# Two token blocks of a product, taken in turns at every matmul instead of one after the other

## The chip, the cores and the metric

The kernel runs on one core of a Trainium2 chip. The metric is device time in microseconds (us), the median over several executions.

## The reference, cut to what matters

One layer of a hybrid encoder for 1024 prompt tokens and 32 sample tokens, 1056 in all: windowed attention and a gated linear recurrence, each with its output projection, a gated merge of the two, and then three large products:

```python
x = x + (g_a * attn_branch + g_b * lru_branch) @ w_o            # 1024 x 1024
gate, up = jnp.split(rms_norm(x, ffn_norm) @ w_gate_up, 2, -1)  # 1024 x 5632
x = x + (jax.nn.silu(gate) * up) @ w_down                       # 2816 x 1024
```

The change touches only these three.

## The kernel before

**Number format.** Every operand of a large product is split into a high part in fp32r and a low part, the rest, also in fp32r. A product is then three matmuls a chunk of 128 rows: high weights by high activations, high weights by low activations, low weights by high activations. In the last three products these are `(wsh, xh)`, `(wsh, xl)`, `(wsl, xh)`.

**Stages.** For the first 924 us TensorE works on the projections, the recurrence and the attention, with matmuls of 352 or 256 token columns. From there on, which is the part that the change touches, the kernel computes `w_o`, `w_gate_up` and `w_down` in 38 "pairs" (`N_PAIRS`): 4 pairs of output blocks for `w_o` (phase 0), 22 for `w_gate_up` (phase 1, one for each pair of gate and up blocks), and 12 for `w_down` (phases 2, 3 and 4, with 4 pairs each, over 4, 4 and 3 chunk groups of the hidden rows). Each pair is a 2 by 2 block product in the form of Strassen and Winograd: seven products (`PRODUCTS`, r = 0 to 6) of sums of weight quarters and sums of activation quarters, in place of eight. A product is 4 chunks (3 in phase 4) by 3 matmuls by 2 token blocks. A token block, n = 0 or 1, is `QB` = 264 columns, and has a PSUM bank of its own: `BANKS = ((0, 1), (4, 5), (2, 3), (6, 7), (0, 1), (4, 5), (6, 7))`, read as product r, block n. Products 4, 5 and 6 thus use the banks of products 0, 1 and 3 again.

**Who does what in a pair.** SyncE's queue loads the pair's weights (`load_pair`, L1729) and, outside phase 1, the residual or partial sum into `res`, a part of `ev` (L1812 loads, L1810 stores what the pair before left there, and L1811 waits until it landed). GpSimd makes the weight sums (L458) and the low weights (L462), ScalarE the high weights (L1151) in four slots that turn, one slot a product, and it copies product 0 out of PSUM (L1187). VectorE combines the others: after product 2 it makes `u2` and `u4` for each block (L1603, L1608), adds them to the residual (L1615), and then adds products 3 to 6 from PSUM (L1629 in phase 1, L1639 in phase 0, L1641 in phases 2 to 4). In phase 1 ScalarE takes product 4 through Silu (L1197). In phase 0 ScalarE also squares the new rows (L1175) and VectorE sums the squares (L1591).

**What TensorE waits for.** Before a product it waits for the low weights (`wlo_done`), in the first pair of a phase also for the low activations, and for each block for its bank: product r of the pair for the reads in the pair before (r under 4), or for `s1_done`, `u4_done`, `c22_done` of the same pair (r = 4, 5, 6). `c22_done` counts VectorE's additions of product 3, `c21_done` those of product 6. The last matmul of each block counts up `mm_done`, for which the readers wait. Between two phases VectorE, ScalarE and GpSimd prepare the next activations (`x_sum` L1574, `x_high` L1167, `part_low` L1552 and L468).

Of the kernel before, what the change touches and what calls it, by code (L numbers as in the profile page):

```python
# [141 lines left out]
QB = HALF // 2  # L142
# [14 lines left out]
BANKS = ((0, 1), (4, 5), (2, 3), (6, 7), (0, 1), (4, 5), (6, 7))  # L157
# [3 lines left out]
def phase_of(p):  # L161
    return max(t for t in range(PHASES) if PHASE_FIRST[t] <= p)


def chunks_of(t):
    return KQ if t < 2 else DOWN_ROWS[t - 2]


def nth_low(lows, t, k):

    return sum(len(lows[u]) for u in range(t)) + lows[t].index(k) + 1
# [17 lines left out]
def build(nc, small_in, x_in, cs_in, w_in, kc_in, vc_in, y_out, kp_out, vp_out, ks_out, vs_out, tail_out):  # L189
# [15 lines left out]
    with ctx:  # L205
# [3 lines left out]
        def sem(name):  # L209
            return ctx.enter_context(nc.semaphore(name))  # L210
# [66 lines left out]
        wsh, wsl = [None] * SLOTS, [None] * SLOTS  # L277
# [10 lines left out]
        xh, xl = [], []  # L288
# [8 lines left out]
        bank = [ctx.enter_context(nc.psum_tensor(f"bank{i}", [P, 512], f32)) for i in range(8)]  # L297
# [79 lines left out]
        mm_done, xsum_done, xhi_done = sem("product_done"), sem("x_sums"), sem("x_part_high")  # L377
# [110 lines left out]
        def _(pe):  # L488
            plan = Plan(job_done, unit_done)

            def mm(*args, **kw):
                return nc.tensor.matmul(*args, **kw)  # L492
# [104 lines left out]
            for t in range(9):  # L597
# [4 lines left out]
                out, c0 = bank[job.bank][:, 0:KVH * HD], min(t * P, T - P)  # L602
                for k in range(KC):
                    if t == 0 and k % 2 == 0:
                        weights(k // 4, k % 4 // 2)
                    w, x = slice(k % 4 * 256, k % 4 * 256 + 256), slice(c0, c0 + P)
                    mm(out, acth[:, k, x], wh[:, k // 4, w], start=k == 0, stop=False)
                    mm(out, acth[:, k, x], wl[:, k // 4, w], start=False, stop=False)
                    i = mm(out, actl[:, k, x], wh[:, k // 4, w], start=False, stop=k == KC - 1)
# [144 lines left out]
            def pair(p):  # L754
                t = phase_of(p)
                for r in range(PRODUCTS):
                    g = PRODUCTS * p + r
                    pe.wait_ge(wlo_done, g + 1)
                    if p == PHASE_FIRST[t]:
                        if r in POOL_LOWS[t]:  # L760
                            pe.wait_ge(plow_done, nth_low(POOL_LOWS, t, r))
                        else:
                            pe.wait_ge(dlow_done, nth_low(DVE_LOWS, t, r))
                    for n in range(2):
                        q = 2 * p + n
                        if p and r < 4:
                            pe.wait_ge((c11_done, c12_done, u2_done, c21_done)[r], q - 1)
                        elif r >= 4:
                            pe.wait_ge((s1_done, u4_done, c22_done)[r - 4], q + 1)
                        if p == PAIR_F0 and r in (1, 2):  # L770
                            pe.wait_ge(std2_done, (2, 0)[r - 1] + n + 1)
                        out, x = bank[BANKS[r][n]][:, 0:QB], slice(n * QB, (n + 1) * QB)
                        parts = [(a, b, k) for k in range(chunks_of(t)) for a, b in ((wsh, xh), (wsh, xl), (wsl, xh))]
                        for j, (a, b, k) in enumerate(parts):
                            i = mm(out, a[g % SLOTS][:, k * P:(k + 1) * P], b[r][:, k, x], start=j == 0 and r < 4,
                                   stop=j == len(parts) - 1, skip_group_check=True)
                        i.then_inc(mm_done, 1)

            def sumsq2():
                pe.wait_ge(ssum_done, 8 * PAIRS_O)  # L780
# [8 lines left out]
            for p in range(N_PAIRS):  # L789
                if p == PAIR_F0:  # L790
                    sumsq2()
                pair(p)
# [1162 lines left out]
```

## Time and profile before

| what | value |
|---|---|
| median of 3 runs | 1815.48 us (1814.91 to 1818.31) |
| profiled execution | 1816.8 us, of which the span is 1815.0 us |
| TensorE busy (matmuls) | 1665.1 us, 92% |
| VectorE busy | 1076.7 us, 59% |
| ScalarE busy | 605.4 us, 33% |
| GpSimd busy | 994.8 us, 55% |

The span is the time from the first to the last instruction of the profiled execution; 1.8 us of its own time lie outside it. Matmuls are pipelined, so the duration of a single one in the profile (290 ns) is much longer than the distance between the starts of two.

### The profile page before, as it was taken

To read this page: it belongs to the slowest core of one execution; us is meant where nothing else is said; L and a number is where in the kernel's file an instruction comes from. 1 tells how busy PE (TensorE), PEld (TensorE's weight loads), DVE (VectorE), ACT (ScalarE), POOL (GpSimd) and SP (SyncE) were. 2 spreads that over 40 slices of the span, in tenths; PEclk is the share of its full clock that TensorE was granted. 3 is DMA by queue.
4 is the path that set the end of the run, shared out by engine and by line. 5 is a ranking of instruction groups with operands and counts; after the bars stand their busy time and mean duration, and the time that the engine had idled before them with its cause. 6 is when DMAs were issued, how large, how long until landed. Compare 5 with 4: busy or idle time off the path is not lost. (4 is left out here: it accounts for less than half of the span.)

```text
span 1815.0 us, 31108 instructions
## 1 busy us (share of the span) xinstructions
PE 1665.1 (92%) x11472; PEld 1597.2 (88%) x11472; DVE 1076.7 (59%) x1769; ACT 605.4 (33%) x1336; POOL 994.8 (55%) x727
## 2 busy tenths in 40 slices
PE   6999999899999999999868759999999997987979
PEld 4999999899998988888758659999999997987978
DVE  5677584459236886868796883333333338565565
ACT  4353335112124342434323333333333334223332
POOL 4756555242322212221548558777777777858775
PEclk9999999899999999999979879999999998998989
DMA  4111112121321312132504302222242221533634
GB/s 155 47 47 59 58 46 69 43 86 60 103 95 60 79 33 72 30 79 85 207 25 143 117 1 94 83 72 94 72 175 75 76 89 49 213 142 106 222 108 161
DMA packets 64081, 164.81 MB, mean 91 GB/s; under 512 B 14336, under 2 KB 22720, under 8 KB 63312
## 3 DMA queue, kind: packets, MB, share of 16 engines
q1 hardware_dynamic: 45504, 143.99, 23.0%
q10 hardware_dynamic: 18448, 19.11, 3.6%
q8 instruction: 80, 1.31, 0.3%
q14 instruction: 49, 0.40, 0.1%
HBM read 122.71 MB, written 40.63 MB: 90 GB/s over the span
## 5 line engine op out<-in xcount | busy, mean ns | idle before, releaser
L492 PE MATMUL bank<-xh,wsh 128*128 128x264 f32 x2072 | 606.7, 293 | 94.1 <-issue 35.1
L492 PE MATMUL bank<-xh,wsl 128*128 128x264 f32 x2072 | 601.6, 290 | 0.0
L492 PE MATMUL bank<-xl,wsh 128*128 128x264 f32 x2072 | 601.3, 290 | 0.0
L492 PEld LDWEIGHTS bank<-xh,wsh 128*128 128x128 f32 x2072 | 404.1, 195 | 100.5 <-issue 82.0
L492 PEld LDWEIGHTS bank<-xl,wsh 128*128 128x128 f32 x2072 | 404.3, 195 | 0.0
L492 PEld LDWEIGHTS bank<-xh,wsl 128*128 128x128 f32 x2072 | 404.1, 195 | 0.0
L411 POOL TENSOR_SCALAR wh<-wraw 128x512 fp32r<-128x512 f32 x136 | 109.4, 804 | 511.8 <-PE bank L492 500.4
L492 PE MATMUL bank<-acth,wh 128*128 128x352 f32 x1008 | 337.3, 335 | 12.2 <-issue 5.7
L492 PE MATMUL bank<-acth,wl 128*128 128x352 f32 x1008 | 327.3, 325 | 0.0
L492 PE MATMUL bank<-actl,wh 128*128 128x352 f32 x1008 | 326.5, 324 | 0.0
L462 POOL TENSOR_TENSOR wsl<-praw,wsh 128x512 fp32r<-128x512 f32 (+1 forms) x152 | 222.1, 1461 | 134.8 <-ACT wsh L1151 134.7
L413 POOL TENSOR_TENSOR wl<-wraw,wh 128x512 fp32r<-128x512 f32 x136 | 202.8, 1491 | 19.4
L492 PEld LDWEIGHTS bank<-acth,wh 128*128 128x128 f32 x1008 | 190.8, 189 | 17.8 <-issue 12.4
L462 POOL TENSOR_TENSOR wsl<-wsum,wsh 128x512 fp32r<-128x512 f32 (+1 forms) x114 | 156.5, 1372 | 89.9 <-ACT wsh L1151 89.8
L492 PEld LDWEIGHTS bank<-actl,wh 128*128 128x128 f32 x1008 | 191.5, 190 | 3.3
L492 PEld LDWEIGHTS bank<-acth,wl 128*128 128x128 f32 x1008 | 190.8, 189 | 0.3
L1151 ACT ACTIVATE wsh<-praw 128x512 fp32r<-128x512 f32 (+1 forms) x152 | 93.8, 617 | 214.5 <-PE bank L492 187.6
L1629 DVE TENSOR_TENSOR ev<-bank,ev 128x264 f32<-128x264 f32 x132 | 56.6, 432 | 175.1 <-PE bank L492 175.1
L1603 DVE SCALAR_TENSOR_TENSOR ev<-bank,ev 128x264 f32<-128x264 f32 x76 | 32.7, 431 | 157.0 <-PE bank L492 157.0
L1151 ACT ACTIVATE wsh<-wsum 128x512 fp32r<-128x512 f32 (+1 forms) x114 | 70.0, 614 | 128.2 <-PE bank L492 89.9
L1167 ACT ACTIVATE xh<-acc 128x2112 fp32r<-128x2112 f32 (+1 forms) x35 | 65.4, 1872 | 81.0 <-DVE acc L1574 72.0
L468 POOL TENSOR_TENSOR xl<-acc,xh 128x2112 fp32r<-128x2112 f32 (+1 forms) x13 | 67.6, 5200 | 36.5 <-ACT xh L1167 36.5
(161 smaller groups left out, 2772.1 us busy)
## 6 DMA issues: line engine op xcount, KB each, us to landing
wraw<-in_weights SPq DMA_DIRECT2D x68, 512.0 KB, 3.5
praw<-in_weights SPq DMA_DIRECT2D x34, 1024.0 KB, 5.0
ev<-x_scratch SPq DMA_DIRECT2D x12, 1056.0 KB, 4.9
h_scratch<-ev SPq DMA_DIRECT2D x44, 264.0 KB, 2.1
acc<-h_scratch SPq DMA_DIRECT2D x4, 2112.0 KB, 12.8
x_scratch<-ev SPq DMA_DIRECT2D x8, 1056.0 KB, 4.1
mb_scratch<-acc ACTq DMA_DIRECT2D x8, 528.0 KB, 2.7
ta_scratch<-tg ACTq DMA_DIRECT2D x24, 176.0 KB, 1.9
```

The lines of the kernel that those rows point to most:

```text
L411: nc.gpsimd.tensor_scalar(wh[:, u, c], wraw[:, u, c], 1.0, 0.0, ALU.mult, ALU.add).then_inc(split_done, 1)
L413: nc.gpsimd.tensor_tensor(wl[:, u, c], wraw[:, u, c], wh[:, u, c].bitcast(f32), ALU.subtract)\
L462: nc.gpsimd.tensor_tensor(w_slot(wsl, p, r), w_part(p, r), w_slot(wsh, p, r).bitcast(f32), ALU.subtract)\
L468: nc.gpsimd.tensor_tensor(xl[k][:, 0:n, :], x_part(t, k), xh[k][:, 0:n, :].bitcast(f32), ALU.subtract)\
L492: return nc.tensor.matmul(*args, **kw)
L1151: f(w_slot(wsh, p, r), w_part(p, r), ACT.Copy).then_inc(whi_done, 1)
L1167: f(xh[k][:, 0:n, :], x_part(t, k), ACT.Copy).then_inc(xhi_done, 1)
L1603: stt(u2(par, n), bank[BANKS[2][n]][:, 0:QB], 0.5 if t == 0 else 1.0, u2(par, n), ALU.mult, ALU.add)\
L1629: V.tensor_tensor(dst, ps, (u4(par, n), None, u2(par, n), u2(par, n))[r - 3], ALU.add)\
```

## The change

In a product the loop over the two blocks moves inside the loop over the matmuls. Before, the 12 matmuls of block 0 run, then the 12 of block 1. After, each step of the sequence is given first for block 0 and then for block 1, with the same slice of the same weights. All waits for both banks now stand ahead of the product's first matmul in the program (each is carried by the instructions that follow it), and the last two matmuls of the product count up `mm_done`, block 0's first.

```diff
                         if p == PAIR_F0 and r in (1, 2):
                             pe.wait_ge(std2_done, (2, 0)[r - 1] + n + 1)
-                        out, x = bank[BANKS[r][n]][:, 0:QB], slice(n * QB, (n + 1) * QB)
-                        parts = [(a, b, k) for k in range(chunks_of(t)) for a, b in ((wsh, xh), (wsh, xl), (wsl, xh))]
-                        for j, (a, b, k) in enumerate(parts):
+                    parts = [(a, b, k) for k in range(chunks_of(t)) for a, b in ((wsh, xh), (wsh, xl), (wsl, xh))]
+                    for j, (a, b, k) in enumerate(parts):
+                        for n in range(2):
+                            out, x = bank[BANKS[r][n]][:, 0:QB], slice(n * QB, (n + 1) * QB)
                             i = mm(out, a[g % SLOTS][:, k * P:(k + 1) * P], b[r][:, k, x], start=j == 0 and r < 4,
                                    stop=j == len(parts) - 1, skip_group_check=True)
-                        i.then_inc(mm_done, 1)
+                            if j == len(parts) - 1:
+                                i.then_inc(mm_done, 1)
```

## Rows read from the trace of the kernel before

**Rows 1.** Span and mean granted TensorE clock.

```profile
core 0: 1815.0 us, clock 0.962
```

**Rows 2.** The page's costliest groups, the TensorE rows of the pairs: busy, mean ns.

```profile
L492 PE MATMUL bank<-xh,wsh 128*128 128x264 f32 x2072 | 606.7, 293 | 94.1 <-issue 35.1
L492 PE MATMUL bank<-xh,wsl 128*128 128x264 f32 x2072 | 601.6, 290 | 0.0
...
L492 PEld LDWEIGHTS bank<-xh,wsh 128*128 128x128 f32 x2072 | 404.1, 195 | 100.5 <-issue 82.0
L492 PEld LDWEIGHTS bank<-xl,wsh 128*128 128x128 f32 x2072 | 404.3, 195 | 0.0
```

**Rows 3.** Busy time by stretch, TensorE alone: width, busy (count), clock, DMA share, GB/s.

```profile
227.37:244.47 17.10, 17.10 (x109) 1.00 0.20 61
254.08:288.26 34.18, 34.18 (x217) 1.00 0.15 46
291.28:302.72 11.44, 11.44 (x73) 1.00 0.30 92
288.42:291.12 2.70, 2.70 (x19) 1.00 0.00 0
302.88:305.61 2.73, 2.73 (x19) 1.00 0.00 0
1092.00:1499.60 407.60, 407.60 (x3361) 1.00 0.25 90
```

**Rows 4.** Waits of TensorE from 1560 us on: total, times, longest.

```profile
PE bank L492 <- DVE ev L1641: 20.4, 8, 4.6
PE bank L492 <- POOL wsl L462: 10.0, 4, 3.6
```

**Rows 5.** VectorE in order of time, phase 1, pair 9 and the start of pair 10.

```profile
1201.88 0.43 DVE L1608 SCALAR_TENSOR_TENSOR ev<-bank,ev 128x264 f32<-128x264 f32 x1
1202.87 0.43 DVE L1603 SCALAR_TENSOR_TENSOR ev<-bank,ev 128x264 f32<-128x264 f32 x1 [0.56 <-PE bank L492]
1203.34 0.43 DVE L1608 SCALAR_TENSOR_TENSOR ev<-bank,ev 128x264 f32<-128x264 f32 x1
1204.32 0.43 DVE L1629 TENSOR_TENSOR ev<-bank,ev 128x264 f32<-128x264 f32 x1 [0.55 <-PE bank L492]
1205.78 0.43 DVE L1629 TENSOR_TENSOR ev<-bank,ev 128x264 f32<-128x264 f32 x1 [1.03 <-PE bank L492]
```

**Rows 6.** The chain that ended last, pieces in order of time, phases 2 and 4.

```profile
1582.36 0.45 DVE ev L1641
...
1602.79 0.43 DVE ev L1641
...
1603.35 1.66 PE bank L492 x6
...
1763.89 0.45 DVE ev L1641
...
1764.35 4.07 DMA out_y<-ev
...
1768.43 4.94 DMA ev<-x_scratch
...
1773.40 1.55 DVE ev L1615 x2
...
1777.69 0.43 DVE ev L1641
...
1778.25 2.45 PE bank L492 x18
1780.70 0.02 issue
1780.73 0.44 DVE ev L1641
...
1793.56 0.43 DVE ev L1641
...
1794.13 17.90 PE bank L492 x144
1812.02 0.02 issue
1812.05 0.43 DVE ev L1641
```

**Rows 7.** VectorE in order of time, phase 4.

```profile
1777.69 2.46 DVE L1641 TENSOR_TENSOR ev<-bank,ev 128x264 f32<-128x264 f32 x7
1780.73 0.43 DVE L1641 TENSOR_TENSOR ev<-bank,ev 128x264 f32<-128x264 f32 x1 [0.58 <-PE bank L492]
```

**Rows 8.** VectorE in order of time, end of phase 0.

```profile
1026.98 0.43 DVE L1639 SCALAR_TENSOR_TENSOR acc<-bank,ev 128x264 f32<-128x264 f32 x1 [0.21 <-PE bank L492]
1027.33 3.69 DVE L1591 TENSOR_TENSOR ssum<-ssum,x1sq 128x264 f32<-128x264 f32 x4
```

## The prediction

> **What bounds the kernel now.** I read the clock and the span first: 1815.0 us at a mean granted clock of 0.962 [rows 1], so TensorE runs nearly all the time at the higher of its two levels (2.4 GHz). Then the page's groups: the matmuls of the pairs are the largest, three kinds of 2072 each, 6216 in all [rows 2]. Then their pace. In the stretch of phase 1 from 1092 to 1499.6 us TensorE is busy for the whole width, 3361 records in 407.60 us [rows 3]; the count has one matmul more than the starts in the stretch (it was under way already), so the distance is 407.60 / 3360 = 121.3 ns. A product of 24 matmuls is 2.91 us, half a product 1.46 us. Over phase 1 nothing else than this pace matters. Last I read the waits and the chain. From 1560 us on, in phases 2 to 4, TensorE waits 8 times, 20.4 us, for VectorE's additions L1641 and 4 times, 10.0 us, for GpSimd's low weights [rows 4]. So there are two things that the change can touch: the distance between matmuls, worth 6.2 us for each nanosecond (6216 x 1 ns), and the hand-overs of PSUM banks in the places where TensorE or VectorE is on the chain.
>
> **What it removes or adds in instructions.** Nothing. The same 6216 matmuls run, with the same operands, counts and waits; only their order within a product changes. The question is whether the new neighbours are cheaper.
>
> *Weights.* Each slice is now given to two neighbouring matmuls, and if one load served both, 3108 or more loads would go. But the order before has such neighbours already: `(wsh, xh)` and `(wsh, xl)` of a chunk use the same slice one after the other, and there are 2072 loads for the first and 2072 for the second [rows 2]. Nobody merges them, so I take 0. The Trainium skill (TensorE: Matmul & The Clock Gate, section "Step-by-step: what each phase is for") says that weights typically stay put across many matmuls and that the separate load instruction lets one load serve several. That rule speaks for this change; here the counts of loads contradict it for neighbours with the same slice. By the rule the sum would be that of rival A below; by the row it is 0.
>
> *Banks.* Now the bank changes at every matmul, before at every 12th (9th in phase 4). The kernel's earlier stages have the same instruction at other rates, all with 352 columns. Dense stretches change bank every 24th matmul: 216 starts from 254.08 to 288.26 are 34.18 / 215 = 159.0 ns, 72 starts from 291.28 to 302.72 are 11.44 / 71 = 161.1 ns. With a change every 6th, 108 starts in 17.10 us are 17.10 / 107 = 159.8 ns. With a change every 3rd, 18 starts in 2.70 and in 2.73 us are 2.70 / 17 = 158.8 and 2.73 / 17 = 160.6 ns [rows 3]. (The counts in the rows are one higher, for the matmul already under way.) So from every 24th to every 3rd nothing moves outside the scatter of the dense stretches themselves, 159.0 to 161.1. I take 0, and keep half that scatter, 1.1 ns either way, as the bounds for what another order of operands can do: 6216 x 1.1 = 6.8 us down or up. A change at every single matmul occurs nowhere, so this is an extension.
>
> **What moves: block 0's end and block 1's start.** Block 0 used to be complete half a product ahead of block 1, now one matmul (0.12 us) ahead. Block 1's bank is now needed one matmul after the product's start, not half a product.
>
> *Phase 1, no cost.* In pair 9 VectorE adds product 3 at 1204.32 and 1205.78, ending at 1206.21 [rows 5]. A matmul's duration is 0.29 us [rows 2], so product 3's last one starts about 0.3 us before its reader, at 1205.5, and product 6 starts two products later: 1205.5 + 2 x 2.91 = 1211.3, 5.1 us of slack. Likewise `u4` of block 1 ends at 1203.77, product 2's last matmul starts at 1202.87 - 0.3, and product 5 comes at 1202.6 + 5.82 = 1208.4, 4.6 us. The change takes 1.46 - 0.12 = 1.34 us from block 1's slack by its earlier need, and up to 0.7 us more because both blocks' reads stand in one queue. Over 2.5 us remain. So the cover is 2 products of TensorE work; it would have to shrink to half to cost anything. The four weight slots wait for the end of both blocks before and after, and see no change except that ScalarE copies block 0 of product 0 just ahead of the next weights, 0.2 us later at most.
>
> *Where the end of a product is on the chain.* When VectorE is idle, it used to add block 0 during block 1's matmuls, and only block 1's addition lay behind the product's end. Now both lie there. Seven additions in a row take 2.46 us, so one starts (2.46 - 0.43) / 6 = 0.34 us after the other [rows 7]; block 0 is ready 0.12 us ahead. The cost is 0.34 - 0.12 = 0.22 us for each such place. The places: the last pair of phase 0, where the squares and their sum follow (1026.98 and 1027.33 [rows 8]); pair 27 (1582.36), pair 34 (1763.89) and pair 35 (1780.73), whose sum must be stored, the next residual loaded and added before product 6 of the next pair gets its bank; and the very last addition at 1812.05 [rows 6]. Five places, 5 x 0.22 = 1.10 us. Pair 36's own is not on the chain, as 17.90 us of matmuls, 144 in a row, follow without a stop.
>
> *Where a product waits for a bank.* Product 6 of pairs 28, 35 and 36 starts when the addition of product 3, block 0, ends (1602.79, 1777.69, 1793.56 [rows 6]). Block 1's addition used to be hidden behind block 0's matmuls; now the second matmul waits for it: 0.34 - 0.12 = 0.22 us in pairs 35 and 36. In pair 28 TensorE starts slowly: the chain shows 6 matmuls in 1.66 us from 1603.35 on [rows 6], at least twice the usual distance, as on the lower clock level (1.2 GHz). With 0.24 us between them the cost is 0.34 - 0.24 = 0.10 us. Together 0.54 us. The other waits for L1641 (there are 8 [rows 4]) lie at ends of phases, in pairs 29 and 33, where the chain does not run through product 6 but through VectorE's `x_sum` and `part_low`, and to ScalarE and GpSimd for the next phase; the delay there is absorbed. `wlo_done` and the low activations are waited for once for both blocks, before and after.
>
> **The sum.** 0 (weights) + 0 (banks) + 0 (phase 1) + 1.10 + 0.54 = +1.6 us. Against the profiled execution (1816.8 us, span 1815.0) this is 1818.4; that execution lies 1.3 us above the median of the runs, 1815.48. Against the median: 1817.1 us, +0.09%, which a measurement of this kernel cannot tell from none (about 0.2%, 3.6 us, is what it can tell).
>
> **The rivals.**
>
> A. *Faster: each slice loads once for two matmuls, or the alternation lets one matmul's end overlap the next.* 264 columns at 2.4 GHz are 110 ns, and the pace is 121.3, so 11.3 ns are at stake. If the second matmul of each couple lost it, 3108 x 11.3 = 35 us: 1780 us. For it: only the new neighbourhood. Against it: the load counts [rows 2] and the flat pace at bank changes [rows 3]. From 0.6 ns a matmul on it decides (3.6 us). Chance 6%.
>
> B. *The order of operands moves the pace within its scatter.* The dense stretches differ by 2.1 ns without a visible reason, so the mean may settle up to 1.1 ns aside: 1810.3 to 1823.9. Chance 15%, of which 5% land below 0.2%, 8% above, the rest between.
>
> C. *Slower: every hand-over of phases 2 to 4 pays, not only those on today's chain.* The loop store, load, add, bank (4.07 + 4.94 + 1.55 us and two additions with their pauses, 13.8 us from 1763.89 to 1777.69 [rows 6]) leaves TensorE no slack in phase 4 and little in the 4-chunk pairs. If each of the 12 down pairs pays both terms, 12 x 0.44 = 5.3 us come on top of 0.22 for phase 0: 1821.0 us. It decides from 8 pairs on (8 x 0.44 = 3.5). For it: 8 waits in 12 pairs. Against it: half of them are phase ends, in which TensorE waits for others anyway. Chance 15%.
>
> D. *The change does not reach the hardware's order.* The order of matmuls is the program's, so this would need a reordering that no row shows; it would give 1815.5. Chance 2%, inside "same".
>
> **How the numbers follow.** The forecast has 62%, practically all within 0.2%. A 6% (faster), B 15% (5 faster, 2 same, 8 slower), C 15% (1 same, 14 slower), D 2% same. The forecast's own tails put 2 of its 62 into slower. Sum: faster 0.11, same 0.65, slower 0.24. The predicted time is 1817.1. The range takes the ends of B and with them C: 1810.5 to 1824.0; outside remain A and the tails.
>
> **What would show it right or wrong.** In the changed kernel: 2072 loads of each kind; the stretch of phase 1 without a wait at 121.3 ns a matmul (a pair is 20.4 us); in phase 1 VectorE's two additions of a product 0.34 us apart instead of 1.46; in pairs 35 and 36 a pause of about 0.2 us between the first and the second matmul of product 6; and at the end two additions behind the last matmuls. It would be wrong if the pace of phase 1 moved by over 0.6 ns, if the load count fell, or if TensorE's waits for L1641 rose by over 3 us.

## The result

The changed kernel takes 1824.35 us (median of 5 runs, 1820.38 to 1826.56) against 1815.48 us before (5 runs, 1814.22 to 1818.31). The ratio is 1.0046, with a 95% interval from 1.0029 to 1.0063: slower, by 8.9 us between the medians. The predicted time was 1817.1 us and the range 1810.5 to 1824.0; by the ratio, 1.0046 x 1815.48 = 1823.8 us, the time lies just inside that range, by the median of the runs 0.35 us above it. The interval of the ratio reaches from 1820.7 to 1826.9 us. But the likeliest case of the prediction was that no difference could be told (0.65), and what came is slower (0.24).

Span and clock of the profiled execution, to be held against [rows 1]: the clock is the same, so it explains nothing.

```profile
core 0: 1818.6 us, clock 0.963
```

The page's groups after, as in [rows 2]: as many matmuls and as many loads of each kind as before. No load was saved.

```profile
L492 PE MATMUL bank<-xh,wsh 128*128 128x264 f32 x2072 | 437.7, 293 | 96.8 <-issue 34.5
...
L492 PEld LDWEIGHTS bank<-xh,wsh 128*128 128x128 f32 x2072 | 335.9, 196 | 102.6 <-issue 84.2
...
L492 PEld LDWEIGHTS bank<-xl,wsh 128*128 128x128 f32 x2072 | 334.0, 195 | 0.0
```

The busy sum fell from 606.7 to 437.7 us for the same count and the same mean of 293 ns. That is no faster work: a record lasts 0.29 us and the next one starts 0.12 us after it, so two neighbours of one kind overlap, and their common time counts once in the sum. The pace has to be read from starts. For that, busy time by stretch (width, busy, count, clock, DMA share, GB/s), for 18 whole pairs of phase 1 (pairs 6 to 23, 3024 matmuls, without a wait) and then one pair of phase 3. Before:

```profile
1112.36:1479.44 367.08, 367.08 (x3027) 1.00 0.26 91
1671.24:1691.64 20.40, 20.40 (x171) 1.00 0.71 257
```

After:

```profile
1110.09:1480.11 370.02, 370.02 (x3027) 1.00 0.25 90
1672.94:1693.38 20.44, 20.44 (x170) 1.00 0.71 259
```

A pair of phase 1 grew from 367.08 / 18 = 20.39 to 370.02 / 18 = 20.56 us, or a matmul from 121.4 to 122.4 ns. The pair in phase 3 grew by only 0.04 us, although it issues the same matmuls. Over the 26 pairs of phases 0 and 1 the pace is worth 26 x 0.163 = 4.2 us.

TensorE's waits from 1560 us on, against [rows 4]: VectorE's additions 1.9 us more, the low weights 0.6 us more, and a wait for `u4` that the list before had at 0.5 us.

```profile
PE bank L492 <- DVE ev L1643: 22.3, 8, 4.6
PE bank L492 <- POOL wsl L462: 10.6, 4, 4.9
PE bank L492 <- DVE ev L1610: 1.2, 1, 1.2
```

From the first matmul of the pairs (923.8 us before, 919.3 after) to the end, the profiled executions took 891.2 and 899.3 us, 8.1 us more, so the loss is in this stage. (The part ahead of it is the same program in both; it took 4.5 us less in the second execution, which is why the two spans differ by only 3.6 us.) By parts: pairs 0 to 3 +1.8, pairs 4 to 25 +4.1, phase 2 +0.6, phase 3 +0.2, pairs 34 to 36 +1.2, pair 37 with the end +0.2. Not all of that need come from the change as such. Pair 0 gives 1.2 us of the first term, and its time falls into two groups whatever the hand-overs: 41.7 to 42.4 us in five of the 14 profiled kernels, 43.0 to 43.5 us in nine, with early and late hand-overs in both groups. Pair 36 gives 1.3 us of the fifth, of which about 0.9 us is a short form of the pair that the kernel before shows and others with its hand-overs don't (see below).

VectorE in phase 1 after, against [rows 5]: both additions of a product now come as one burst (x2) after 1 to 5 us of idleness, and TensorE still doesn't wait for them. In the pairs inside phase 1 (5 to 24) the hand-overs are covered.

```profile
1204.14 0.77 DVE L1631 TENSOR_TENSOR ev<-bank,ev 128x264 f32<-128x264 f32 x2 [1.23 <-PE bank L492]
1210.01 0.77 DVE L1631 TENSOR_TENSOR ev<-bank,ev 128x264 f32<-128x264 f32 x2 [5.10 <-PE bank L492]
1212.95 0.77 DVE L1631 TENSOR_TENSOR ev<-bank,ev 128x264 f32<-128x264 f32 x2 [2.17 <-PE bank L492]
```

The end of the chain after, against [rows 6]: product 6 of pair 36 starts at 1797.51, which is 0.14 us after the second addition (1796.94 + 0.43). In the kernel before it started 0.14 us after the first (1793.56 + 0.43 to 1794.13). The second matmul of product 6 starts 0.19 us after the first in both kernels, so the pause between them that the prediction named isn't there: the first one waits.

```profile
1796.60 0.14 DVE ev L1643
1796.74 0.21 issue
1796.94 0.43 DVE ev L1643
1797.37 0.14 issue
1797.51 17.75 PE bank L492 x143
```

### The profile page after: what moved, and what is told of

The parts are those of the page before. It is cut to its first block and busy times, and to the rows that moved or that the text cites. A ratio compares the mean times of both kernels' runs of the same rounds, so it can differ in the third digit from the quotient of the medians.

```text
span 1818.6 us, 31137 instructions
## 1 busy us (share of the span) xinstructions
PE 1668.6 (92%) x11472; PEld 1601.5 (88%) x11472; DVE 1065.2 (59%) x1769; ACT 598.2 (33%) x1336; POOL 999.1 (55%) x727
## 5 line engine op out<-in xcount | busy, mean ns | idle before, releaser
L492 PE MATMUL bank<-xh,wsh 128*128 128x264 f32 x2072 | 437.7, 293 | 96.8 <-issue 34.5
L492 PE MATMUL bank<-xl,wsh 128*128 128x264 f32 x2072 | 434.1, 292 | 0.0
L492 PE MATMUL bank<-xh,wsl 128*128 128x264 f32 x2072 | 433.7, 292 | 0.0
L492 PEld LDWEIGHTS bank<-xh,wsh 128*128 128x128 f32 x2072 | 335.9, 196 | 102.6 <-issue 84.2
L492 PEld LDWEIGHTS bank<-xl,wsh 128*128 128x128 f32 x2072 | 334.0, 195 | 0.0
L492 PEld LDWEIGHTS bank<-xh,wsl 128*128 128x128 f32 x2072 | 333.0, 195 | 0.0
L462 POOL TENSOR_TENSOR wsl<-praw,wsh 128x512 fp32r<-128x512 f32 (+1 forms) x152 | 226.2, 1488 | 135.7 <-ACT wsh L1153 135.6
L1631 DVE TENSOR_TENSOR ev<-bank,ev 128x264 f32<-128x264 f32 x132 | 50.9, 427 | 173.9 <-PE bank L492 173.9
```

What stands on the lines that cost most here:

```text
L462: nc.gpsimd.tensor_tensor(w_slot(wsl, p, r), w_part(p, r), w_slot(wsh, p, r).bitcast(f32), ALU.subtract)\
L1631: V.tensor_tensor(dst, ps, (u4(par, n), None, u2(par, n), u2(par, n))[r - 3], ALU.add)\
```

## The experiments

Two questions: what in the new order slows the matmuls, and what the hand-overs cost. A hand-over is the point where TensorE reports a block's bank as complete or waits until it was read. They are called late where both banks are waited for ahead of the product and both blocks are reported with its last two matmuls, as in the changed kernel. Of each edit only the main lines are shown, with `...` or words for what is left out. "A phase 1 pair" below is the width of the same 18 pairs, 6 to 23, over 18. For one order of matmuls it repeats to 0.01 us from one kernel to another (367.08 us in the kernel before and in two runs of its order with late hand-overs, on different chips), so one profiled execution settles a pace where a time would not: single executions of one kernel differ by some microseconds (the kernel before took 1813.3, 1816.9 and 1822.4 us beside three of these sets).

**Turns at every chunk.**

```diff
+steps = [(n, *o, k) for k in range(K) for n in range(2) for o in (hh, hl, lh)]
```

> The blocks take turns at every chunk (three matmuls a block), hand-overs as in the changed kernel. Theory P1 (a change of bank or of token columns costs a little each time): a phase 1 pair lies a third of the way from 20.39 us (before) to 20.56 (after), about 20.44. Theory P2 (the neighbour with the same slice of weights costs): as many equal neighbours as before, so 20.39. Theory P3 (the pace depends on the exact sequence only, through no single cause): any value between 20.2 and 20.7.

Measured (width, busy, count, clock, DMA share, GB/s):

```profile
1109.80:1475.20 365.40, 365.40 (x3026) 1.00 0.26 91
```

20.30 us a pair. A cost for each change of bank or columns (P1) would have put it above 20.39, and equal neighbours (P2) at 20.39. It fell below both, with seven turns in a product instead of one. 1814.72 us in one execution, and 891.5 us from the first matmul of the pairs to the end, although the hand-overs are late.

**Turns at every matmul, no equal neighbours.**

```diff
+steps = [(n, *o, (k + n * K // 2) % K) for k in range(K) for o in (hh, hl, lh) for n in range(2)]
```

> The bank and the token columns change at every matmul as in the changed kernel, but block 1 is half the chunks ahead, so that no two neighbours use the same slice of weights. P1: 20.56 us a pair in phase 1, as in the changed kernel. P2 (equal neighbours cost): less than 20.39, as there are none. P3: any value between.

```profile
1112.07:1480.41 368.34, 368.34 (x3026) 1.00 0.25 91
```

20.46 us, between. Here block 1's columns are of another chunk too, so this run alone doesn't say that weights matter. 1822.69 us in one execution.

**The old order in another sequence of the three matmuls.**

```diff
-... for a, b in ((wsh, xh), (wsh, xl), (wsl, xh))]
+... for a, b in ((wsh, xh), (wsl, xh), (wsh, xl))]
```

> The kernel before with the three matmuls of a chunk in another sequence: high by high, low weights by high, high weights by low. No two neighbours use the same slice of weights; bank, waits and reports as before. P2 (equal neighbours cost): below 20.39 us a pair in phase 1. P1: 20.39. P3: another value, within 0.2 us either way.

```profile
1110.95:1478.03 367.08, 367.08 (x3026) 1.00 0.26 91
```

Exactly the 367.08 us of the kernel before, and place by place in the 24 matmuls of a product the distances agree to 0.2 ns (the first five are 121.7, 115.8, 121.3, 122.1 and 118.3 ns before). In this order it makes no difference whether neighbours share a slice of weights: P2 is refuted. Whether `xh` or `xl` is read makes none either. 1816.76 us in one execution.

**The new order, both blocks reading the same columns.** Block 1's results are block 0's.

```diff
-x = slice(n * QB, (n + 1) * QB)
+x = slice(0, QB)
```

> The changed kernel, but both blocks read block 0's token columns, so block 1's results are block 0's: the bank still changes at every matmul, the columns at every second one. If the change of columns carries the slower pace, a phase 1 pair falls from 20.56 us to 20.39 or under; if the change of bank carries it, it stays at 20.56.

**The new order, both blocks writing one bank.** The blocks' sums are mixed. Besides the line shown, the sum of a product is started only once, and both blocks are reported together, with the last matmul.

```diff
-out = bank[BANKS[r][n]][:, 0:QB]
+out = bank[BANKS[r][0]][:, 0:QB]
```

> The changed kernel, but block 1's matmuls write into block 0's bank, so the sums of both blocks are mixed and block 1's bank keeps old values: the columns alternate at every matmul, the bank never. If the change of bank carries the slower pace, a phase 1 pair falls to 20.39 us or under; if the columns carry it, it stays at 20.56. If the pace belongs to the whole sequence and not to one of the two, both this run and the last come out at still other values.

The same stretch, same columns first:

```profile
1111.94:1479.02 367.08, 367.08 (x3026) 1.00 0.26 91
```

One bank:

```profile
1111.28:1481.30 370.02, 370.02 (x3027) 1.00 0.25 90
1675.65:1696.20 20.55, 20.55 (x170) 1.00 0.70 257
```

This pair of runs separates the two. With the bank fixed nothing changes: 370.02 us, the changed kernel's value, and again the same distances place by place. With the columns fixed the loss of pace is gone (though not the old pattern place by place: the first three distances are 122.5, 121.7 and 120.0 ns instead of 121.7, 115.8 and 121.3). This run has as many equal neighbours of weights as the changed kernel, four `wsh` in a row, and still shows 367.08 us. The slower pace comes with the sequence of activation columns, not with the change of bank. The second row of the last fence adds something: the same pair of phase 3 that took 20.44 us in the changed kernel takes 20.55 here, while phase 2's took 20.44 in both. So one sequence of matmuls has more than one pace, and what it gets can differ from phase to phase and between kernels with equal reads. The two took 1821.2 and 1823.54 us in one execution each. The better pace of the first did not show in full in its time: its stage from the first matmul of the pairs took 898.2 us against 899.3 in the changed kernel, as pairs 32 and 33 took 2.1 us more and pair 4 0.5 us more.

**Block 1's columns from 256 on, new and old order.** Block 1 works on shifted tokens.

```diff
-x = slice(n * QB, (n + 1) * QB)
+x = slice(n * 256, n * 256 + QB)
```

> The changed kernel, but block 1 reads its 264 activation columns from column 256 on instead of from 264, so its results are those of shifted tokens; everything else is as in the changed kernel. Both blocks' reads then start at a multiple of 1024 bytes within a chunk's row instead of one at 0 and one at 1056. Theory (the pace follows the start addresses of the activation reads, not their order as such): a phase 1 pair leaves 20.56 us, towards that of the run in which both blocks read the same columns (20.39) or under. Rival (it is the alternation between two places, whatever their addresses): 20.56 us stays.

> The kernel before with the same shift of block 1's reads to column 256 (its results are those of shifted tokens). Theory (start addresses): a phase 1 pair leaves 20.39 us, and comes out equal to that of the new order with the shift, as then no order can be better than another. Rival (the order as such): 20.39 us stays, 0.17 us below the new order's.

New order:

```profile
1113.80:1485.08 371.28, 371.28 (x3027) 1.00 0.25 90
```

Old order:

```profile
1112.01:1483.29 371.28, 371.28 (x3027) 1.00 0.25 90
1676.74:1697.09 20.35, 20.35 (x171) 1.00 0.71 259
```

Both orders run at 371.28 / 18 = 20.63 us: the start address matters, and the old order isn't faster by nature. But the expectation that the shift would bring the pace towards 20.39 or lower missed, and the old order with the shift shows 20.63 in phase 1, 20.35 in phases 0 and 3 and 20.25 in phase 2, for the same sequence of reads. So the start addresses alone don't fix the pace either. Place by place, the old order with the shift shows the same 12 distances for block 1 as for block 0 (123.3, 122.5, 120.0 ns and so on), while in the kernel before they differ (block 0 121.7, 115.8, 121.3; block 1 122.1, 122.5, 122.5). And block 0, which reads the same columns in both, takes 1473 ns for its 12 matmuls in one and 1450 ns in the other. 1827.34 and 1822.25 us in one execution each.

**The hand-overs alone**, with the old order: one execution first, then the same kernel timed on another chip.

```diff
 for n in range(2): ...wait for bank n...          # both ahead of the product
+steps = [(n, *o, k) for n in range(2) for k in range(K) for o in (hh, hl, lh)]
...
+if j >= len(steps) - 2:
+    i.then_inc(mm_done, 1)
```

> The old order of matmuls, but both banks are waited for ahead of the product and both blocks are reported with its last two matmuls: the hand-overs of the change alone. Expected: 20.39 us a pair in phase 1 as before, and the rest of the loss, phases 2 to 4 and the starts of phases, as in the changed kernel: pair 36 about 17.2 us instead of 15.9, the last four pairs together 1.2 us longer than before. If instead the waits move the pace of matmuls, phase 1 shows 20.56.

> The hand-overs of the change alone, with the old order of matmuls, timed: 20.39 us a pair in phase 1. The changed kernel is 1.0046 times the one before; its slower pace is worth 25 x 0.165 + about 0.3 = 4.4 us (0.24%), so this one should come out at 1.002 (3 to 5 us slower than before). If it were at 1.0046 the pace would not matter to the time; at 1.000, the hand-overs would not.

The first took 1819.36 us, at 20.39 us a pair in phase 1. Pair 36 took 17.13 us, as expected, but from pair 34 to the end it was 0.5 us longer than before instead of the expected 1.2, as pair 34 was 1.2 us shorter. The pace of the second:

```profile
1111.61:1478.69 367.08, 367.08 (x3026) 1.00 0.25 91
```

20.39 us a pair, as expected, so the waits don't touch the pace. Timed: 1819.78 us (9 runs, 1817.11 to 1824.34) against 1814.53 (20 runs), ratio 1.0032 (1.0020 to 1.0045), that is 5.8 us, with 3.6 to 8.2 us as its interval. That is probably more than half of the whole loss, and at least twice the 1.6 us of the prediction. The expectation was 3 to 5 us. The two profiled executions of this kernel, on two chips, agree in every one of the 38 pairs to 0.03 us, and their stages took 895.6 and 895.7 us, 4.5 us more than before, which fits the timing. By pairs against the kernel before: pair 0 +1.6, pair 25 +0.5, pair 29 +0.6, pair 30 +1.0, pair 34 -1.2, pair 35 +0.3, pair 36 +1.3, all others together +0.4. VectorE in phase 4 of this run (start, duration, count), to hold against [rows 7]:

```profile
1790.81 4.18 DVE L1620 TENSOR_TENSOR ev<-ev 128x528 f32<-128x528 f32 x3 [1.50 <-DMA ev<-x_scratch]
1794.91 2.12 DVE L1646 TENSOR_TENSOR ev<-bank,ev 128x264 f32<-128x264 f32 x6
1798.15 0.77 DVE L1646 TENSOR_TENSOR ev<-bank,ev 128x264 f32<-128x264 f32 x2 [1.12 <-PE bank L492]
```

The same place in the run with the old hand-overs and the other sequence:

```profile
1789.23 4.34 DVE L1615 TENSOR_TENSOR ev<-ev 128x528 f32<-128x528 f32 x3 [2.02 <-DMA ev<-x_scratch]
1793.49 2.46 DVE L1641 TENSOR_TENSOR ev<-bank,ev 128x264 f32<-128x264 f32 x7
1796.53 0.43 DVE L1641 TENSOR_TENSOR ev<-bank,ev 128x264 f32<-128x264 f32 x1 [0.58 <-PE bank L492]
```

Seven additions in a row and a late eighth became six and a late pair (1.12 us of idleness before it instead of 0.58): product 6 starts after the second addition. Pairs 35 and 36 take 17.16 and 17.13 us with the late hand-over, 16.83 and 16.80 with the old one: +0.33 a pair. In the profiled execution of the kernel before, though, pair 36 took 15.87 us. Its three residual additions (L1615) needed 3.58 us instead of 4.34, and its load 4.78 instead of 4.93:

```profile
1790.06 3.58 DVE L1615 TENSOR_TENSOR ev<-ev 128x528 f32<-128x528 f32 x3 [1.81 <-DMA ev<-x_scratch]
```

Among the 14 profiled kernels this short pair 36 (15.9 us) occurs twice, both among the six with early hand-overs; the eight with late ones all have 17.1 to 17.2. Two in six against none in eight can be chance.

**Staggered turns, and turns at every second chunk.** Each bank is waited for just ahead of its block's first matmul, each block is reported by its own last one.

```diff
+for n in (0, 0, 1, 0, 1, 0, 1, 1): ...three matmuls of block n's next chunk...
```

> Chunks of three matmuls, taken from the blocks in the order 0 0 1 0 1 0 1 1 (0 0 1 0 1 1 in phase 4); block 1's bank is waited for just ahead of its first matmul, 0.73 us into the product, and block 0 is reported 0.73 us before the product's end, which covers an addition of 0.34 us. Theory (the pace comes from the sequence, the rest of the loss from the hand-overs): hand-overs as before, so pair 36 at 16.8 us as in the control with the old block order, and a phase 1 pair at about 20.30 us as with turns at every chunk; the stage from the first matmul of the pairs to the end about 891 us or less. Rival (other neighbours, other pace): a phase 1 pair anywhere from 20.2 to 20.6.

> As the staggered one, but turns at every second chunk (0 0 1 1 0 0 1 1; phase 4 as there). If the pace falls with the number of turns between, a phase 1 pair lies between 20.30 us (a turn at every chunk) and 20.39 us (one turn); if it belongs to the exact sequence, anywhere from 20.2 to 20.6. Hand-overs as in the kernel before.

Staggered:

```profile
1111.98:1480.74 368.76, 368.76 (x3027) 1.00 0.25 91
```

Every second chunk:

```profile
1111.76:1481.36 369.60, 369.60 (x3027) 1.00 0.25 90
```

20.49 and 20.53 us a pair: with 5 and 3 turns in a product the pace is above both that of 1 turn (20.39) and that of 7 turns (20.30), so it doesn't follow the number of turns. The hand-overs did what was expected, with pairs 35 and 36 at 16.82 or 16.83 us. The stage took 898.0 and 898.6 us, so the hoped-for 891 missed by the pace and by longer starts of phases (pair 26 35.6 and 35.7 us against 34.6 before, pair 0 of the first 43.5 against 41.8, pair 4 of the second 47.3 against 46.0). 1820.89 and 1821.88 us in one execution each.

**Turns at every chunk, with hand-overs of their own, timed.**

```diff
+for n in (0, 1, 0, 1, 0, 1, 0, 1): ...three matmuls of block n's next chunk...
```

> Turns at every chunk, but block 1's bank is waited for just ahead of its first matmul (0.36 us into the product), and block 0 is reported with its own last matmul, 0.36 us ahead of the end; an addition takes 0.34 us from start to start, so both hand-overs should be covered. Theory: 20.30 us a pair in phase 1 as in the first run with these turns, pairs 35 and 36 at 16.8 minus 0.2 us, no more wait than before; against the kernel before a gain of 25 x 0.09 = 2.3 us in phases 0 and 1 and about 1.5 us in the others, 0.2%: a ratio of 0.998. Rival (the moved waits change the sequence's pace, as with the staggered order): 20.4 to 20.6, ratio 1.000 to 1.002.

```profile
1111.71:1477.11 365.40, 365.40 (x3027) 1.00 0.26 91
```

The fast pace stayed, 20.30 us, and pairs 35 and 36 fell to 16.72 and 16.71. Yet the time is 1816.01 us (12 runs, 1813.6 to 1817.48) against 1814.53 (20 runs): ratio 1.0004 (0.9994 to 1.0013), no difference. The expected 0.998 lies below the interval. The time is that of the rival, but not for its reason, as the pace did not slow. In the profile the 2.3 us that the pace gives in phases 0 and 1 are lost again in pairs that begin a phase: pairs 0, 4, 26, 30 and 34 together took 4.3 us more than in the kernel before. Why is open. This order repairs the loss of the change but isn't better than the kernel before; none of the versions timed here is.

## Why the prediction was right or wrong, step by step

The prediction named signs by which it would be wrong. One of them came: the pace of phase 1 moved by 1.0 ns, over the 0.6 ns named. The load count did not fall, and the waits for VectorE's additions rose by 1.9 us, under the 3 us named. That the time came out at the edge of the range is owed to the width taken for rival B, not to the sum of 1.6 us.

**Weights: right.** Equal neighbours cost and save nothing. The counts [rows 2] said so ahead; the old order without equal neighbours keeps 367.08 us, and so does the new order with all of them and the columns fixed. Rival A did not come. The Trainium skill (TensorE: Matmul & The Clock Gate, section "Step-by-step: what each phase is for") says that the separate load instruction lets you load once and matmul repeatedly. This trace does not show it: 2072 loads of each kind, after as before.

**Banks: right, but it was the wrong question.** The run with one bank shows that changing it at every matmul costs nothing. The step that failed is the term "0 (banks)" for the pace as a whole. The stretches of [rows 3] vary the bank, but not the columns that neighbours read; the scatter between stretches with equal turns of banks (159.0 to 161.1 ns) was the warning that something else moves the pace. I had it as rival B, with 15% and a bound of 1.1 ns; measured were +1.0 ns a matmul in phases 0 and 1 and +0.3 in pairs 27, 31 and 32. That is 4.2 us of the 6.8 us bound.

**Phase 1's cover: right inside the phase.** No wait appeared in pairs 5 to 24, and the hand-overs alone kept 20.39 us. The last pair of the phase, 25, did pay (below).

**Places where a product waits for a bank: mis-sized, by a reading error.** I let block 0's matmul go as soon as its own bank was free and only the second wait, 0.34 - 0.12 = 0.22 us. But both waits stand ahead of the first matmul, and the rows after show TensorE starting 0.14 us after the second addition: the cost is 0.34 us a place, in pair 28 too, where I had 0.10 (product 6 starts 4.17 us after product 5's last matmul instead of 3.84, 0.33 us more). For pairs 35 and 36 as a whole the forecast's two terms give 0.44 us each; measured were 0.33. From the start of VectorE's burst to the end of the last addition it is 4.01 us with late hand-overs and 3.47 with the old ones (the fences above), 0.54 more, but the residual additions ahead of it took 4.18 instead of 4.34 us, and the rest lies in the transfers. The end was sized rightly: pair 37 grew by 0.21 us, forecast 0.22.

**The other waits were not all absorbed.** In pair 25 product 5 waits for block 1's `u4`, 1.63 us instead of 0.72, and product 0 of pair 26 now waits for both Silu copies; the pair grew by 0.5 us, of which pair 26 gave 0.2 back. In pair 29 the same wait grew from 0.67 to 1.40.

**The sum of the hand-overs: 1.6 us predicted, some 5.8 timed.** Against the run with old hand-overs and another sequence the profile shows only 1.3 us (stages of 895.7 and 894.4 us), against the kernel before 4.5 us. The difference lies in single places that take one of two times from one kernel to another (pair 36: 15.9 or 16.8 us with early hand-overs; pair 0: 41.8 or 43.5), worth 1 to 2 us each, and the hand-overs alone don't decide them: turns at every chunk took 891.5 us with late hand-overs and 893.3 with early ones. The repeat on two chips shows that they need not be chance of an execution; that they belong to the kernel rests on this one repeat. What sets them, and whether the late hand-over itself loses the short form of pair 36, stays open. So that the hand-overs of the change cost time is shown by the timing; against a kernel whose pairs 0 and 36 are in the same form, only the 1.3 us above are seen.

**Rival C** had the right sign. Its price of 0.44 us for each of the 12 down pairs is not what happened: pairs 27, 31 and 32 with late hand-overs and the old pace take their 20.39 us. Slower came from two causes together, of which I gave each less than it was worth: with the pace at B's upper side and the hand-overs at C's size the sum is 4.2 + 5.8 = 10.0 us. That is near the 8.9 measured, but with 3.6 to 8.2 us for the second term the agreement proves little. The share of the pace is read from profiles alone: no timing separates it, as the intervals of the changed kernel (1.0029 to 1.0063) and of the hand-overs alone (1.0020 to 1.0045) overlap.

## What to carry to other kernels

A flat pace of back-to-back matmuls isn't a constant of the shape. Where two stretches of a trace with the same instruction differ by 1%, reordering the reads may move it by as much, either way (here from 20.30 to 20.63 us a pair), and over thousands of matmuls that is microseconds. Compare starts over whole repetitions in one profile, which resolves 0.01 us where timings need many runs; but time the kernel too, as a better pace need not arrive in the time: the order at 20.30 us was no faster than that at 20.39. And before pricing a wait that is moved ahead of interleaved work, look at which instruction carries it: two waits ahead of the first matmul make it wait for the later one.

## What was not expected of the hardware

- The pace of the same 24 matmuls repeats exactly, product after product, and has a few values: 20.44 and 20.56 us a pair for the new order, 20.25, 20.35 and 20.63 for the old order with shifted columns, 20.39 in every pair of the old order without a wait. Within a run of pairs without a stop it held (in one kernel it alternated between 20.45 and 20.48), but between phases, after stops, it could differ. What picks the value wasn't found.
- Changing the PSUM bank at every matmul instead of never costs nothing: 370.02 us for 3024 matmuls either way.
- Repeating a slice of weights or not makes no difference in the old order: 367.08 us either way.
- Moving block 1's reads from column 264 to 256 slowed the old order from 20.39 to 20.63 us a pair in phase 1, but sped it up to 20.35 in phases 0 and 3 and to 20.25 in phase 2.
